# Encoder block on eight cores: PSUM banks assigned by longest time since their last group instead of a fixed rotation

**Profile.** One profiled execution on the slowest core, in us unless ns is written; L12 is line 12 of the kernel. 1 busy time (PEld: TensorE's weight loads), 2 busy tenths in 40 slices (PEclk: granted clock), 3 DMA queues, 4 the chain that ended last, 5 costly groups with the idle time before them and its releaser, 6 DMA issues.

```text
span 1551.5 us, 25520 instructions; the slowest of 8 cores (1543.5 to 1551.5 us)
## 1 busy us (share of the span) xinstructions
PE 1446.7 (93%) x7864; PEld 647.5 (42%) x7864; DVE 899.0 (58%) x1761; ACT 850.4 (55%) x1359; POOL 456.2 (29%) x391
## 2 busy tenths in 40 slices
PE   4689899999999999999999999999999999999997
PEld 1334443444434444344434444344443444344443
DVE  2475664444965378743775449652686437754872
ACT  3155666335774276643774367742766427752761
POOL 0000452302642036400552025410364004520570
PEclk9799999999999999999999999999999999999999
DMA  8695996559877975447544476345653475334642
GB/s 181 154 240 141 237 190 171 109 147 223 241 220 172 247 230 170 141 145 200 173 161 142 133 216 199 131 154 153 202 186 129 142 207 177 123 129 156 191 157 75
DMA packets 59843, 267.40 MB, mean 172 GB/s; under 512 B 6976, under 2 KB 19520, under 8 KB 35392
## 3 DMA queue, kind: packets, MB, share of 16 engines
q1 hardware_dynamic: 54816, 231.17, 47.4%
q0 software_dynamic: 4896, 34.61, 13.5%
HBM read 242.29 MB, written 40.37 MB: 182 GB/s over the span
## 4 chain that ended last, share of the span: by engine, by line
PE 59%; DVE 13%; ACT 11%; issue 9%; DMA 5%; SPq 1%; POOL 1%; DVEq 0%; ACTq 0%; POOLq 0%
PE ps L477 38%; PE ps L605 18%; DVE acc L906 3%; ACT mx L641 2%; DVE acc L902 2%; PE ps L545 2%; DMA ring<-w_all 2%; DVE xb L779 2%; DMA tiles_s<-tiles 1%; ACT bb L729 1%; DVE ed L927 1%; ACT L653 1%; DMA scr<-ring 1%; ACT acc L619 1%; DVE vt L828 1%
## 5 line engine op out<-in xcount | busy, mean ns | idle before, releaser
L477 PE MATMUL ps<-y,ring 128*128 128x512 bf16 x3584 | 809.4, 385 | 23.3 <-DVE vt L828 6.9
L477 PEld LDWEIGHTS ps<-y,ring 128*128 128x128 bf16 x3584 | 349.9, 99 | 461.3 <-issue 69.1
L982 POOL TENSOR_TENSOR acc<-acc,bb 128x510 f32<-128x510 f32 x176 | 223.8, 1272 | 769.5 <-DVE acc L902 768.6
L605 PE MATMUL ps<-g,ring 128*128 128x512 bf16 x1408 | 310.4, 379 | 0.3 <-issue 0.3
L957 POOL TENSOR_TENSOR g<-acc 128x510 bf16<-128x510 f32 x176 | 223.6, 1272 | 7.5 <-ACT acc L619 7.2
L605 PEld LDWEIGHTS ps<-g,ring 128*128 128x128 bf16 x1408 | 137.7, 98 | 166.9 <-issue 1.2
L779 DVE SCALAR_TENSOR_TENSOR y<-xb,vecs_s,st_r 128x512 bf16<-128x512 f32 x128 | 86.2, 747 | 132.6 <-ACT st_r L656 132.6
L641 ACT ACTIVATE mx<-xb 128x512 bf16<-128x512 f32 x184 | 98.9, 615 | 108.9 <-PE ps L477 82.3
L727 ACT ACTIVATE acc<-ps,vecs_s 128x510 f32<-128x510 f32 x176 | 137.0, 778 | 37.6 <-PE ps L477 28.0
L909 DVE SCALAR_TENSOR_TENSOR acc<-ps,vecs_s,acc 128x510 f32<-128x510 f32 x176 | 131.7, 748 | 19.0 <-DVE acc L906 0.9
L732 ACT ACTIVATE acc<-ps,vecs_s 128x510 f32<-128x510 f32 x176 | 138.0, 784 | 3.7 <-PE ps L477 3.7
(11 more groups left out here) (123 smaller groups left out, 1009.0 us busy)
## 6 DMA issues: line engine op xcount, KB each, us to landing
ring<-scr SPq DMA_DIRECT2D x138, 1024.0 KB, 5.4
ring<-w_all POOLq DMA_DIRECT2D x30, 1024.0 KB, 14.8
scr<-ring SPq DMA_DIRECT2D x21, 1024.0 KB, 10.8
ash<-a SPq DMA_DIRECT2D x128, 135.0 KB, 5.7
xb<-xs SPq DMA_DIRECT2D x33, 512.0 KB, 6.9
outT<-xb SPq DMA_DIRECT2D x64, 256.0 KB, 6.3
ring<-scr SPq DMA_DIRECT2D x12, 768.0 KB, 4.2
ring<-w_all POOLq DMA_DIRECT2D x4, 768.0 KB, 13.1
```

The lines of the kernel that those rows point to most:

```text
L477: mm = pe.matmul(out, lhsT, rhs, start=(i == 0), stop=(i == len(pairs) - 1))
L605: mm = pe.matmul(psb[b][:, :], rv[:, c, i * 128:(i + 1) * 128], g[:, f0 + c, :], start=f0 + c == 0, stop=f0 + c == NFC - 1)
L982: pool.tensor_tensor(out=ag[:, 2:TT], in0=ag[:, 2:TT], in1=bbuf[jj % 2][:, 2:TT], op=ALU.add).then_inc(p_add, 1)
```

**Old kernel.**

- time, median of 3 (lowest to highest): 1551.71 us (1550.62 to 1552.33)
- profiled execution, its own time: 1553.05 us
- span of the slowest core, core 2: 1551.5 us
- spans of all cores: 1543.5 to 1551.5 us
- TensorE busy in the span: 1446.7 us (93%)
- VectorE, ScalarE, GpSimd busy: 899.0 us (58%), 850.4 us (55%), 456.2 us (29%)
- mean granted TensorE clock, core 2: 0.978

**Task.**

```python
def reference(x, ...):                       # x (4, 8192, 1024) float32
    h = x
    y = rms_norm(h, mix_norm_g)
    z = y @ w_in + b_in                      # 2048 columns: value | gate | u | v
    a = value * sigmoid(gate)
    a = silu(layer_norm(causal_dwconv(a, conv_a_w, conv_a_b)))       # 31 taps
    v = layer_norm(gelu(v))                  # blocks of 128 positions, 8 heads
    b = gelu(u) * (tril(w_s) @ v + b_s)
    h = h + concat(a, b) @ w_out
    y2 = rms_norm(h, ffn_norm_g)
    up = causal_dwconv(y2 @ w_up, conv_f_w, conv_f_b)                # 3 taps, 5632 columns
    gate, val = split(up)
    h = h + (silu(gate) * val) @ w_down
    return rms_norm(h, final_norm_g)
```

**Modification.** The plan no longer moves a pointer over the banks and skips those that are held. It keeps a list of the banks that are not held: a group takes the first one; a bank that is not held goes to the end of the list at once, a held one at the stage where it is released. Where no bank is held, both plans give each group the bank of eight groups earlier. The order of the stages, the instructions and the semaphores are the same; only bank numbers and use counts differ.

```diff
 def bank_plan(order):
 
     count = [0] * 8
-    held = set()
     plan = {}
-    state = {"next": 0}
+    idle = list(range(8))
 
     def take(label, hold=False):
-        for _ in range(8):
-            b = state["next"]
-            state["next"] = (b + 1) % 8
-            if b not in held:
-                if hold:
-                    held.add(b)
-                count[b] += 1
-                plan[label] = (b, count[b])
-                return
-        raise RuntimeError("all banks are held")
+        b = idle.pop(0)
+        if not hold:
+            idle.append(b)
+        count[b] += 1
+        plan[label] = (b, count[b])
+
+    def release(label):
+        idle.append(plan[label][0])
 
...
         elif kind == "y" and stage[3] == 0:
-            held.discard(plan[("stat", stage[1], stage[2])][0])
+            release(("stat", stage[1], stage[2]))
...
         elif kind == "lna":
-            held.discard(plan[("mean", stage[1])][0])
-            held.discard(plan[("msq", stage[1])][0])
+            release(("mean", stage[1]))
+            release(("msq", stage[1]))
...
             if gi == 2:
                 for i in range(4):
-                    held.discard(plan[("dn", ti, sw * 4 + i)][0])
+                    release(("dn", ti, sw * 4 + i))
     return plan
```

**Forecast.** The prediction took TensorE, busy 93% of the span, to bound the kernel. 1551.7 - 6.1 = 1545.6 us, with a little put back for growing waits, gave 1546.0 us, between 1543.5 and 1551.0.

**Effect.** Change in run time: -0.45%.

With the new plan the kernel took 1542.67 to 1544.99 us (median 1543.95) against 1551.37 us of the kernel before (median of six, 1550.62 to 1552.33). The ratio is 0.9955, with a 95% interval of 0.9941 to 0.9969: 7.0 us less (4.8 to 9.2).

What follows compares the result with a forecast made beforehand.

Steps and rivals of the forecast that it cites:

- Where the plans differ: Bank plans: with nothing held both reuse a bank after eight groups; they differ only while down groups hold four banks.
- the waits for the banks of gate and sp groups: TensorE waits in the up units on reads L902 (gate, 4.4 us) and L828 (sp, 6.9 us); claimed to stay.
- The hand count: At a tile's end: four invv groups take the in 2 groups' banks; four down banks go to the next up unit.
- No wait in its place: At the tile's end: in 2 banks free at 897.89, over 4 us before TensorE needs them; no new wait seen.
- The gain is kept: Behind the tile's border: invv reads, gate evictions and g3 squares, released by TensorE, move up; nearly all 6.1 us kept.
- The feared turn: Up units after the border: VectorE paces, L828 and L902 waits (11.3 us) double, giving 1556.9 us; slower had chance 0.05.
- 6.1 us from the idle times: Tile ends: the first invv group's 1.01 us wait on L947 goes, six times, 6.1 us in all.
- put a little back: Allowance for waits that grow, between the sum of 1545.6 us and the predicted 1546.0 us.

**Why the prediction was right.**

- **The cause.** The main cause of the measured 7.0 us (4.8 to 9.2) is one wait per tile border, six in all: by the fixed rotation the first group of invv, the stage of the input projection that runs right after the down groups, got the bank of the very last down group, and TensorE stood until VectorE had added it to the residual. The list gives the four invv groups the banks of four input-projection groups, the last of which ScalarE had read four microseconds earlier. Each border became 1.17 us shorter, and six times that is 7.0 us. Two runs show the cause from both sides, against a kernel before of 1550.1 us beside them. With the old rotation and this one bank passed over at each border, the kernel took 1540.0 and 1541.5 us (0.9938 of before, 0.9916 to 0.9959). With the list and this one bank put back, it took 1550.7 us (1.0008 of before, 0.9993 to 1.0023), and the wait was back in the trace with 6.1 us in six times. No run shows any other effect of the order of banks.
- **Where the plans differ.** The forecast followed the two plans and said that they can only differ while the down groups hold four banks, since with nothing held both come back to a bank after eight groups. So the waits for the banks of gate and sp groups inside the up units should stay. They did: 4.4 and 6.9 us before and after. The hand count was a little too narrow: 68 of the 764 groups get the bank of another group than before, also just after the four banks are let go, among them two groups of the input projection and three down groups in the middle of a tile. Of all these only the first invv group had waited. The list looks like a better policy for the whole kernel, and its gain comes from one place.
- **No wait in its place.** The forecast said that the banks of the last four input-projection groups are free 4 us ahead and that the down banks pass to the next up unit, the last some 12 us later. After the change no new wait of TensorE appears in the steady tiles.
- **The gain is kept.** TensorE releases what follows at the border, so the forecast expected nearly the whole wait to be kept. The border, from the first matmul of the last down unit to the first invv matmul, fell from 6.35 to 5.18 us. With the clock held at full speed by added matmuls in both kernels, four whole tiles fell from 718.60 to 713.94 us, the same 1.17 us for each, so nothing behind the border ate it up. The feared turn, that VectorE paces the up units and their bank waits double to make 1556.9 us, did not come: these waits did not move by a tenth.
- **What was sized too small.** The forecast took 6.1 us from the idle times and put a little back, for 1546.0 us or 5.7 us less; measured are 7.0 us less, a median of 1543.95 us, near the lower end of the stated range. The term that was too small is the price of one wait. The idle time of 1.01 us is counted from the modelled end of the last matmul, which takes 379 ns by its row, while matmuls in a row start every 0.216 us (24 of them in 5.18 us). The start came therefore 1.17 us late, 0.16 us more than the idle time says. Intervals between starts, not the idle column, give the price of such a wait. The little that was put back for growing waits was not needed.
- **What was not seen.** The clock. Behind a wait of about 3.5 us on ScalarE in each tile the granted clock fell to 0.5 (1.2 GHz) for a few microseconds, behind 48 of 48 such waits on the eight cores before and 32 of 48 after, although the waits themselves are the same. In the profiled execution of each kernel the falls cost 11.8 to 12.6 us per core before and 7.9 to 11.8 us after, those behind a 2.9 us wait in tile 1 included. That is some 3 us less on the average core, but next to nothing between the two slowest cores, which set the time (12.1 and 11.8 us). The 7.0 us of the bank waits alone make up the measured 7.0 us; the interval of 4.8 to 9.2 us leaves room for a small share of the clock. With that wait filled with matmuls on zeros in both kernels, the clock held and a tile was still 1.17 us shorter. The times of this pair, 1542.75 and 1536.92 us, are 5.8 us apart, with single executions 4.0 to 8.8 us apart, which agrees with 7.0 but is too coarse to show it.
- **What stays open.** Why the clock falls behind a wait of 3.58 us in one tile and not behind an equal wait in another. The count goes with the length of the tile: of the four kernels whose wait on ScalarE was not filled, the two with the bank wait had 48 falls of 48, the two without it 32 of 48. A shift in when the waits come, by the shorter tiles, would fit, and is only argued.

**What to carry to other kernels.**

When buffers are handed out by a static plan, list for each group who used its buffer last and how long ago that reader was done; a rotation that is fine with nothing held can give a just-finished buffer to the very next group as soon as some are held and let go together. One moved index can be worth as much as a new policy, so follow both plans through the one stretch where they differ and ask the trace for the wait there. On a kernel that TensorE bounds, price a wait by the distance of the matmul starts around it.

**What the runs showed of the hardware.**

- The clock fell behind the wait of 3.5 to 3.8 us in the norm (48 of 48 before) and behind one of 2.9 us in tile 1 (on every core), never at the 1.01 us bank waits: there it stayed at 1.00 before the change. In between, a wait of 2.0 us for a weight load was followed by a fall on one core of each filled kernel, and on another core by none. The Trainium skill, "TensorE: Matmul & The Clock Gate", section "A second HAM failure mode: psum-queue depth-cycling", tells of a kernel whose short idles between matmul groups, as it cycled through the PSUM banks, made the clock swing; here bank waits of 1.01 us did not.
- Most falls behind the wait in the norm cost 1.3 to 1.7 us each, estimated as busy time times (1 - granted clock), and the longest 3.0 us. In 4 us behind the wait 11 matmuls begin where the clock averages 0.61, and 17 where it stays at 1.00. With the waits filled the kernel before took 1542.75 us in place of 1550.1, so keeping TensorE busy there was worth as much as the change itself.
- Cores with the same program and the same waits had unlike falls. After the change each core had four behind its six waits in the norm, but not the same four: cores 0 and 1 had none behind the second and the fifth, core 3 none behind the third and the fifth, core 6 none behind the fourth and the sixth. All falls together cost 7.9 us on one core and 11.8 us on another in the same execution. The Trainium skill, "TensorE: Matmul & The Clock Gate", Part 1, says that the activity monitor runs free of the kernel's start, so that the moment of a change of clock varies between runs; the spread over the cores agrees with it, and no run here tests it.
